# Eight places instead of seven for the experts' weights, with two rows kept in memory meanwhile

## The edit

Row buffers, turned activations and tensors that are not used in the expert loop (`work`, `scT`, `wif`, `lam`, `late`, `sheet`, `cols1`, a part of `wroute`) are laid side by side in `flank`, which gives two places of 4096 floats. Places rotate modulo 8. The last two units of the loop are put into places 0 and 1 (`place_of`), not into the two in `flank`, where plain rotation would put them. Rows 0 and 1, which are needed much later, are written to memory before the loop and read back after the product p0. The row `norm_f_g` loads when `moe_upped` has reached 30, not 32; the row `hy_bias_2` after the two rows.

```diff
+        TAIL = 4 * D + KD * N
+        flank, flank_parts = both("flank", [P, TAIL + 768 + 3 * 256 + 2 * P + S1_ROWS + KD * (NG + NE)])
+        work = flank[:, TAIL:TAIL + 768]
...
+        row_stash = nc.dram_tensor("row_stash", (2, D), F32, kind="Internal").ap()
...
-        PLACES = R + 2
+        PLACES = R + 3
...
         def moe_place(m):
-            if m == PLACES - 1:
-                return flank[:, 2 * D:2 * D + 4096]
+            if m > R:
+                return flank[:, 4096 * (m - R - 1):4096 * (m - R)]
             return ring[:, R if m == R else (N_BEFORE + FREED[m]) % R, :]
+        def place_of(i):
+            return (i if i < WHOLE else i - UNITS) % PLACES
...
-                w2u = [moe_place((WHOLE + j) % PLACES).rearrange("p (k n) -> p k n", k=KF) for j in range(2)]
+                w2u = [moe_place(place_of(WHOLE + j)).rearrange("p (k n) -> p k n", k=KF) for j in range(2)]
...
             dve.wait_ge(s["rowsh_in"], 16)
+            dve.wait_ge(s["rows_back"], 16 * 2)
...
-            pool.wait_ge(moe["upped"], 2 * PAIRS)
+            pool.wait_ge(s["rows_g"], 1)
+            for i in range(2):
+                pool.dma_start(row_stash[i:i + 1, :], rows[0:1, i, :]).then_inc(s["rows_kept"], 16)
+            pool.wait_ge(moe["upped"], 2 * (PAIRS - 1))
             pool.dma_start(rows[:, 2, :], w["norm_f_g"].rearrange("(a n) -> a n", a=1).broadcast_to([P, D])).then_inc(s["rowf_in"], 16)
+            full(pool, "hy0_0")
+            for i in range(2):
+                pool.dma_start(rows[:, i, :], row_stash[i:i + 1, :].broadcast_to([P, D])).then_inc(s["rows_back"], 16)
             pool.dma_start(rows[:, 3, :], w["hy_bias_2"].rearrange("a o n -> a (o n)").broadcast_to([P, D])).then_inc(s["rowsh_in"], 16)
...
             def set_free(m):
-                if m == PLACES - 1:
+                if m == R + 1:
                     full(sp, "logits")
-                    sp.wait_ge(s["rows_g"], 1)
+                    sp.wait_ge(s["rows_kept"], 16 * 2)
+                elif m == R + 2:
+                    full(sp, "logits")
...
-                    computed(*order[i - PLACES])
+                    computed(*order[max(j for j in range(i) if place_of(j) == place_of(i))])
...
-                    sp.dma_start(moe_place((WHOLE + j) % PLACES)[:, k * D:(k + 1) * D], src[:, k, :]).then_inc(last_piece[k], 16)
+                    sp.dma_start(moe_place(place_of(WHOLE + j))[:, k * D:(k + 1) * D], src[:, k, :]).then_inc(last_piece[k], 16)
...
-                computed(*max(order[j] for j in range(len(order)) if j % PLACES == last_of[AT[i]]))
+                computed(*max(order[j] for j in range(len(order)) if place_of(j) == last_of[AT[i]]))
```

More of the change, by code:

```diff
@@ L168, in two_blocks @@
         arena, arena_parts = both("arena", [P, 16384])
-        flank, flank_parts = both("flank", [P, 4 * D + KD * N])
+        TAIL = 4 * D + KD * N
+        flank, flank_parts = both("flank", [P, TAIL + 768 + 3 * 256 + 2 * P + S1_ROWS + KD * (NG + NE)])
         rows = flank[:, 0:4 * D].rearrange("p (r n) -> p r n", r=4)
         actT, actT_parts = [f[:, 4 * D:4 * D + KD * N].rearrange("p (k n) -> p k n", k=KD) for f in (flank, flank_parts)]
+        work = flank[:, TAIL:TAIL + 768]
+        scT, wif, lam = [flank[:, TAIL + o:TAIL + o + 256].rearrange("p (k c) -> p k c", k=k) for o, k in ((768, KD), (1024, KD), (1280, 4))]
+        late, sheet = [flank[:, TAIL + o:TAIL + o + P] for o in (1536, 1664)]
+        cols1 = flank[:, TAIL + 1792:TAIL + 1792 + S1_ROWS]
+        wroute = flank[:, TAIL + 1792 + S1_ROWS:].rearrange("p (k c) -> p k c", k=KD)
+        row_stash = nc.dram_tensor("row_stash", (2, D), F32, kind="Internal").ap()
         ident = sb("ident", [P, P])
@@ L175, in two_blocks @@
         upto = sb("upto", [P, P])
-        late = sb("late", [P, P])
         slots = sb("slots", [P, C])
         eps = sb("eps", [P, 1])
-        sheet = sb("sheet", [P, P])
-        cols1 = sb("cols1", [P, S1_ROWS])
         gmoe = sb("gmoe", [P, KD])
@@ L184, in two_blocks @@
         msq = sb("msq", [P, 24, 2])
-        work = sb("work", [P, 768])
-        wif = sb("wif", [P, KD, 32])
-        wroute = sb("wroute", [P, KD, NG + NE])
         rbias = sb("rbias", [P, NG + NE])
@@ L190, in two_blocks @@
         adaT = sb("adaT", [P, 32, 2])
-        scT = sb("scT", [P, KD, 32])
         pick = sb("pick", [P, 2 * H])
@@ L195, in two_blocks @@
         count_i = sb("count_i", [1, 1], I32)
-        lam = sb("lam", [P, 4, 64])
         subg = sb("subg", [P, DV])
@@ L349, in two_blocks @@
                      "misc_in norm_hat norm_rms out_stored p_ready qk_ready order_ready pick_ready G2_ready O_ms O_clamped rope_done rope_in "
-                     "route_exp route_in rows1_in rows2_in rowf_in rows_g rowsh_in rowsp_in sheet1_in sheet2_in silu_c "
+                     "route_exp route_in rows1_in rows2_in rowf_in rows_kept rows_back rows_g rowsh_in rowsp_in sheet1_in sheet2_in silu_c "
                      "gut_silu dft_in v_ones pool_low upped wroute_in x0_in x1_in x_new xexp xmax ").split():
             s[name] = sem(name)
-        PLACES = R + 2
+        PLACES = R + 3
         def moe_sems(tag):
```

## What the kernel has to compute

```python
# first block: mixer, memory cross attention, then
x = x + hierarchical_moe(rmsnorm(x), w_rg, b_rg, w_re, b_re, w1, w3, w2)  # 32 experts, top 2 of one group
x = rmsnorm(x, norm_f_g)
# each expert: (silu(x @ w1) * (x @ w3)) @ w2, with w1, w3: 1024 x 512 and w2: 512 x 1024
# second block, its first products
hc = modulate(rmsnorm(ctx, g_mix_pre), csh1, csc1)
kv_c = hc @ w_in[:, OFF_K:OFF_G]          # units p4x and p5x
h = modulate(rmsnorm(x, g_mix_pre), sh1, sc1)
proj = h @ w_in                           # units p0, p1, ...
```

## The kernel as it stood

| what | before |
|---|---|
| median of three runs | 1319.6 us (1318.97 to 1320.26) |
| the profiled execution's own time | 1319.89 us |
| its span in the profile | 1318.1 us |
| TensorE (PE) busy | 1279.4 us, 97% |
| VectorE (DVE), ScalarE (ACT) busy | 699.9 us, 500.4 us |
| SyncE's queue (q1) | 352.86 MB, 69.1% of 16 engines' span |
| mean granted TensorE clock | 0.998 |

### Its profile

One profiled execution on the slowest core, in us unless ns is written; L12 is line 12 of the kernel. 1 busy time (PEld: TensorE's weight loads), 2 busy tenths in 40 slices (PEclk: granted clock), 3 DMA queues, 4 the chain that ended last, 5 costly groups with the idle time before them and its releaser, 6 DMA issues.

```text
span 1318.1 us, 17839 instructions
## 1 busy us (share of the span) xinstructions
PE 1279.4 (97%) x7078; PEld 891.5 (68%) x7078; DVE 699.9 (53%) x1198; ACT 500.4 (38%) x766; POOL 77.7 (6%) x86
## 2 busy tenths in 40 slices
PE   8999999999999999999999999999999999999998
PEld 7987886976675454444454444459956687799986
DVE  5665678667564322223222222257875878755552
ACT  5556574344332111111111111156414585744442
POOL 6730200100000000000000000000000000000000
PEclk9999999999999999999999999999999999999999
DMA  9644648949855999999999999995505335655540
GB/s 352 239 180 164 227 144 299 348 178 340 309 202 222 403 429 426 426 429 428 427 427 427 428 426 429 423 385 175 192 1 206 129 136 158 194 164 180 191 160 33
DMA packets 102212, 363.67 MB, mean 276 GB/s; under 512 B 4098, under 2 KB 28933, under 8 KB 90032
## 3 DMA queue, kind: packets, MB, share of 16 engines
q1 hardware_dynamic: 98656, 352.86, 69.1%
q0 software_dynamic: 3280, 9.58, 2.2%
q10 hardware_dynamic: 192, 0.06, 0.0%
HBM read 361.43 MB, written 1.05 MB: 275 GB/s over the span
## 4 chain that ended last, share of the span: by engine, by line
PE 84%; DVE 8%; ACT 4%; issue 2%; DMA 1%; ACTq 0%; DVEq 0%
PE bank L531 37%; PE bank L924 17%; PE bank L942 8%; PE bank L901 5%; PE bank L1289 5%; PE bank L971 3%; DVE ring_parts L1337 2%; PE bank L932 1%; PE bank L1092 1%; ACT ring_parts L2164 1%; PE bank L585 1%; DMA ring<-in_w_xkv 1%; PE bank L620 1%; PE bank L853 1%; PE bank L925 1%
## 5 line engine op out<-in xcount | busy, mean ns | idle before, releaser
L2164 ACT ACTIVATE ring_parts<-ring 128x1024 fp32r<-128x1024 f32 x234 | 242.6, 1057 | 227.8 <-PE bank L531 200.3
L1337 DVE TENSOR_TENSOR ring_parts<-ring,ring_parts 128x1024 fp32r<-128x1024 f32 x214 | 257.1, 1223 | 131.1 <-ACT ring_parts L2164 128.4
L531 PE MATMUL bank<-ring_parts,arena_parts 128*128 128x512 f32 x1056 | 271.8, 392 | 3.6 <-ACT ring_parts L2164 1.5
L531 PEld LDWEIGHTS bank<-ring_parts,arena_parts 128*128 128x128 f32 x1056 | 196.5, 188 | 48.9 <-ACT ring_parts L2164 2.9
L531 PE MATMUL bank<-arena_parts,ring_parts 128*128 128x256 f32 x1504 | 198.0, 284 | 2.8 <-DVE ring_parts L1337 1.6
L924 PE MATMUL bank<-ring,arena 128*64 128x512 f32 x432 | 192.3, 598 | 7.9 <-issue 7.9
L925 PE MATMUL bank<-ring,arena 128*64 128x512 f32 x448 | 199.6, 599 | 0.0
L531 PEld LDWEIGHTS bank<-arena_parts,ring_parts 128*128 128x128 f32 x1504 | 190.1, 192 | 4.9 <-issue 3.1
L924 PEld LDWEIGHTS bank<-ring,arena 128*64 128x64 f32 x432 | 57.8, 138 | 128.3 <-issue 128.1
L531 PE MATMUL bank<-ring_parts 128*128 128x512 f32 (+1 forms) x624 | 117.1, 346 | 2.1 <-DVE ring_parts L1337 1.2
L531 PEld LDWEIGHTS bank<-ring_parts 128*128 128x128 f32 x624 | 96.6, 190 | 22.1 <-issue 7.9
(11 more groups left out here) (391 smaller groups left out, 1419.6 us busy)
## 6 DMA issues: line engine op xcount, KB each, us to landing
ring<-in_w SPq DMA_DIRECT2D x81, 2048.0 KB, 21.5
ring<-in_w_in SPq DMA_DIRECT2D x27, 2048.0 KB, 9.8
flank<-in_w SPq DMA_DIRECT2D x13, 2048.0 KB, 22.2
ring<-in_w_ada SPq DMA_DIRECT2D x12, 2048.0 KB, 8.6
ring<-in_w_ffn_gate SPq DMA_DIRECT2D x11, 1024.0 KB, 5.4
ring<-in_w_ffn_up SPq DMA_DIRECT2D x11, 1024.0 KB, 8.0
ring<-in_w_ffn_down SPq DMA_DIRECT2D x5, 2048.0 KB, 7.7
ring<-in_w_xkv SPq DMA_DIRECT2D x4, 2048.0 KB, 16.6
```

The source lines that it names most:

```text
L531: mm = pe.matmul(ps[:, o:o + width], *pair, start=(o == 0 and kk == 0 and ha + hw == 0), stop=(kk == kn - 1 and (ha, hw) == terms[-1] and ...
L1337: dve.tensor_tensor(low, src, high, ALU.subtract).then_inc(low_ready, 1)
L2164: act.activation(high, src, ACT.Copy).then_inc(high_ready, 1)
```

## Forecast, written ahead of the run

The prediction saw two close limits in the expert loop: the weight queue at 428 GB/s and TensorE's 10.7 us of stalls. It summed -4.9 + 1.2 + 4.7 to about +1 us, 1320.4 us, within 1316.5 to 1323.0.

## Measured

New time over old: 1.0036, so close to no change.

| what | before | after |
|---|---|---|
| median of seven runs of each | 1320.15 us (1318.97 to 1325.26) | 1325.68 us (1323.12 to 1327.47) |
| ratio to before, 95% interval | | 1.0036 (1.0022 to 1.0051) |
| the profiled execution's own time | 1319.89 us | 1324.70 us |
| its span in the profile | 1318.1 us | 1323.0 us |
| mean granted TensorE clock | 0.998 | 0.994 |

The change made the kernel slower: by the ratio 0.36% or about 4.8 us (the medians lie 5.5 us apart, the two spans 4.9). The windows after (columns as in the earlier trace rows) show first that the eighth place does what it is for.

A forecast was written before the change was run, and what follows sets the result against it.

The forecast's parts named there:

- the loop would end 3.7 us earlier: Expert loop: the eighth place lands later units 4.9 us earlier, less 1.2 us for norm_f_g, so it ends 3.7 us earlier.
- The 1.2 us that the row norm_f_g was to cost inside the stream: Expert loop's weight queue: norm_f_g loads one step earlier, 0.5 MB at 428 GB/s, costing about 1.2 us.
- p4x would be loaded only after the last down product: Loop's end: p4x and p5x go to the last two w2's places, so their loads wait until the last down product ends.
- the term for the late p4x, +4.7 us: Loop's end: p4x, 7.7 us to land, arrives about 879; +4.7 us in the sum, TensorE starting 1 us later than before.
- behind that I see nothing that the change touches on the path: After TensorE's start on p4x: the change costs nothing further on the path, so no term was added.
- the kept rows would come back unnoticed: After the loop: the rows kept in memory return in a stretch with a half-empty queue; no term in the sum.

## Looking back

### Why the prediction was wrong

The main cause of the measured loss is the one that the prediction put against the gain, but larger than it made it: the next block's first weights, p4x, can be loaded only when the last down product of the expert loop is done, because the last two w2 were put into the places that p4x and p5x take. Shown both ways: with other places for the last four units, and all else of the change kept, the kernel took 1317.50 us, 0.9978 (0.9967 to 0.9989) of the kernel before; with that late release alone added to the kernel before, it took 1328.69 us, 1.0061 (1.0045 to 1.0078).

Point by point:

- That the loop would end 3.7 us earlier, as the eighth place fills an idle stretch of the queue, was right in size: the last down product started 4.49 us earlier, of which 0.93 us were there when the loop began (its first matmul at 416.04 instead of 416.97), so 3.56 us were won inside it. Single traces differ by some 2 us here: from that first matmul to the last down product the loop with eight places took 447.81 us in the changed kernel, and 447.75 and 449.27 in two other kernels with the same loop; with seven places it took 451.37 us, and 453.50 in a second kernel. The 1.2 us that the row norm_f_g was to cost inside the stream were not measured apart.
- That p4x would be loaded only after the last down product was right: the load was issued at 870.98 instead of 856.25.
- The size of the term for the late p4x, +4.7 us, is the first thing that failed: from the start of the last down product to TensorE's start on p4x it took 6.74 us longer than before. Some 0.4 us of the difference are rounding (868.34 + 7.09 - 3.7 puts the end of that product at 871.7, not near 871), 1.6 are the load: the prediction took 7.7 us from issue to landing, the time of loads of another weight, `w_ffn_down`; it was 9.3, and 9.5 with no other load behind it. Loads of p4x's own size and rows can land as fast as 7.7 us: in the kernel before one issued at 926.12 on an idle queue took 7.7 us, and with p4x loaded alone the next load, p5x, took 7.74. So neither the other weight nor the loads behind explain the 1.6 us; their cause is not shown. With p4x loaded alone the trace has a packet of 16 KB of the instruction queue (q8), begun at 880.23 as the last bytes of p4x came in; whether it held the landing up is not shown either.
- The second failed step, and the larger one, is "behind that I see nothing that the change touches on the path", which put the clock at nothing. TensorE's last matmul of the loop ended near 874.7 us and its next began at 881.48. In this gap the granted clock fell to 0.50, that is 1.2 of 2.4 GHz, and it was still 0.50 from 884 to 886 us, when the product on p4x was running. That product took 13.91 us instead of 11.17. With 50 idle transposes in the gap the clock stayed at 1.00, the product took 11.17 us and the kernel 1323.24 us. The Trainium skill, "TensorE: Matmul & The Clock Gate", Part 1, says that the array's clock is gated to half, 1.2 GHz, when the engine has been idle and is released again by activity; the trace agrees, with 0.50 and 1.00.

The sum by the traces: 4.49 us won by the start of the last down product; 17.63 us from there to the first matmul on p4x instead of 10.89, which is 6.74 lost; 2.74 lost on the slower product; together 5.0 us. The forecast had 1 us. Of the 4 us between them 2.74 are the clock, which was not in the sum, and 1.6 are the load; some 0.3 us go the other way, as the loop ended 0.8 us earlier than forecast and the rounding takes back 0.4. That the kept rows would come back unnoticed was borne out: the second product on the new weights started 5.00 us late and the spans lie 4.9 us apart, so next to nothing was lost behind it, and the kernel that kept this and released the places in time was faster than before.

### What to carry to other kernels

When buffers rotate, look at what is loaded into each one after the loop as well as inside it: the last unit to be consumed should sit where the next stage needs its buffer last, and one more buffer can cost more at the hand-over than it gains inside. Price a load that falls onto an idle queue from issue to landing, not by bytes over rate (4.9 us), and with a margin: two loads of the same size and rows took 7.7 and 9.5 us in one run. A gap in TensorE of several microseconds can have a second price, the product behind it at half clock (2.7 us behind a gap of 6.8 us here, 1.4 us in another run); it is read in the granted clock of narrow windows.

### What the runs showed of the hardware

The load of p4x, 2 MB in rows of 2 KB, took 9.48 us alone on an idle queue, of which the bytes moved in some 6 us: hardly any moved in the 1.1 us from its issue to 874 us, and after 880 us, when all but the last few were there, 2.4 us passed until it counted as landed. A load of the same size and rows in the kernel before, issued at 926.12, took 7.7 us: no bytes moved before 927.0 us or after 933.5 us, so some 0.4 us passed behind the last ones until it counted as landed. The Trainium skill, "DMA: Bandwidth & Descriptors", in "Anatomy of one DMA — SWDGE (gpsimd) path", has a fixed cost of about 2 us, most of it after the last bytes; it says this of GpSimd's path, and by its figures a load of this size would take about 6.8 us, an estimate. The measurements, on SyncE's queue, are 0.9 and 2.7 us longer, and only in the slower load was the wait after the last bytes as long as that.

In these traces the length of a wait of TensorE did not by itself decide whether its clock fell. Ahead of the last step of the expert loop it waited for weights in every kernel (in the changed one the load that it needed landed at 844.56 us, and it went on at 844.65). With p4x's release moved, a wait of 2.53 us that ended at 845.87 us was followed by 0.50 of the clock from 848 to 850 us, and with p4x loaded alone one of 3.02 us by 0.50 from 846 to 848 us; in the changed kernel a wait of the same 2.53 us, to 844.65 us, was not followed by a fall (clock 1.00 from 800 to 850 us), and neither was one of 2.81 us, to 852.12 us, with the late release added to the kernel before (1.00 from 852 to 858 us). The traces do not tell why.
